# Gate rows in float32r terms, z's halves side by side, and a table of pauses in a two-block transformer kernel

### Which function is being tuned?

```python
# first block: mLSTM gates (4 heads), then the FFN
w = exp(b_t - b_s + i_s - m_t)            # decay of a chunk, from gate rows over 256 tokens
h = num / max(abs(den), exp(-m_t))
x = x + (silu(conv(u[..., :2816])) * u[..., 2816:]) @ w_down     # z @ w_down: 256 x 2816 by 2816 x 1024
x = rmsnorm(x, norm_final_g)
# second block: gated delta rule (8 heads), from log-decays g and beta
g = cumsum(g)
decay = where(tril, exp(g[:, None] - g[None, :]), 0)
a_mat = strict_tril((k * beta) @ k.T * decay) + eye
sol = triangular_solve(a_mat, [v * beta, k * beta * exp(g)])
o = (q * exp(g)) @ S + tril(q @ k.T * decay) @ v_new
# between them: sliding-window, cross- and stick-breaking attention, and
mod = silu(c) @ w_ada + b_ada             # modulation, 1024 x 3072 and the like
```

### What was edited?

The `HOLD` table gives, for each named step, how many dense quarters it is put off (a step that isn't in the table keeps its one, new places have none); `pause` replaces `yield`. The modulation pieces get a similar hold. `zhi` and `zlo` become halves of one tile, so for 14 of the 16 down units hi by hi and lo by hi are one matmul of 512 columns, and VectorE adds the two halves. The decay rows are split once into two float32r terms on partitions 0 to 7 and 32 to 39 of a zeroed tile, and one float32r matmul of 512 columns per head takes the place of two in float32. The mLSTM rows are read from a tile of 128 partitions that is zeroed at the start. The sums for the final norm (`dacc`) come one dense quarter later.

```diff
+HOLD = {
+    ('ada', 10, 0): 1, ('ada', 10, 1): 2, ('ada', 105, 0): 0, ('ada', 105, 1): 1, ('ada', 122, 0): 2, ('ada', 17, 0): 1,
...
+    ('stick', 20, 4, 0): 1, ('stick', 4, 2): 2, ('window', 0, 1): 2, ('window', 1, 0): 3, ('window', 1, 3): 2,
...
+}
+def pause(*tag, say=None, usual=1):
+    for _ in range(HOLD.get(tag, usual)):
+        yield say
...
+            if not self.carried:
+                self.hold = HOLD.get(("ada", k, 0), 0)
             self.carried += [(k, 0), (k, 1)]
...
+        elif k in range(self.at("down"), self.at("qkva")):
+            self.hold = HOLD.get(("ada", k, 1), 1)
+        else:
+            self.hold = HOLD.get(("ada", k, 1), 0)
...
-        if self.carried:
+        self.hold -= 1
+        if self.carried and self.hold < 0:
             self.ada_part()
...
             if c < 7:
-                add("dacc", c)
+                later(lambda: add("dacc", c))
...
             add("g_neg")
+            add("g_zero")
             add("g_a", 2)
-            yield
+            yield from pause("gdn_gates", 3)
             add("g_m", 2)
+            add("g_hi")
+            add("g_lo")
...
-        zhi = sb("zhi", [P, FC, T], F32R, pf)
-        zlo = sb("zlo", [P, FC, T], F32R, pf)
+        zz = sb("zz", [P, 2, FC, T], F32R, pf)
+        zhi, zlo = zz[:, 0, :, :], zz[:, 1, :, :]
...
+                    act.activation(decay[0:8, 0:T], R2[:, T:2 * T], ACT.Copy)
+                    act.activation(decay[0:8, T:2 * T], R2[:, 0:T], ACT.Copy).then_inc(*tick("g_hi"))
...
+            own.mark(v.memset(wide[:, :], 0.0))
...
+                        bank = bank_of("down", 2 * n + 1)
+                        if n < 7:
+                            own.mark(v.tensor_tensor(x[:, n, :], bank[:, T:2 * T], x[:, n, :], ALU.add))
+                            e.wait_ge(*own.last)
+                        v.tensor_tensor(x[:, n, :], bank[:, 0:T], x[:, n, :], ALU.add).then_inc(*tick("res"))
...
+                elif kind == "g_zero":
+                    v.memset(decay.bitcast(F32), 0.0).then_inc(*tick("g_zero"))
+                elif kind == "g_lo":
+                    e.wait_ge(*on("g_hi"))
+                    low(decay[32:40, 0:T], R2[:, T:2 * T], decay[0:8, 0:T])
+                    low(decay[32:40, T:2 * T], R2[:, 0:T], decay[0:8, T:2 * T]).then_inc(*tick("g_lo"))
...
-                    turns = ("hh", "hl", "lh") if fresh else ("hh", "lh", "hl")
+                    twin = name == "down" and n < 14
+                    turns = ("bh", "hl") if twin else ("hh", "hl", "lh") if fresh else ("hh", "lh", "hl")
...
+                            if half == "bh":
+                                t.matmul(bank.rearrange("p (h t) -> p h t", h=2), wh[:, c, :], zz[:, :, k0 + c, :],
+                                         start=part == 0 and k0 == 0 and c == 0, stop=False, skip_group_check=True)
+                                continue
...
-                    t.matmul(bank[:, 0:T], selh, R2[0:4, 0:T], start=True, stop=False, skip_group_check=True)
-                    t.matmul(bank[:, T:384], selh, R2[0:4, P:T], start=False, stop=False, skip_group_check=True)
+                    t.matmul(bank[:, 0:T], selh, wide[:, 0:T], start=True, stop=False, skip_group_check=True)
+                    t.matmul(bank[:, T:384], selh, wide[:, P:T], start=False, stop=False, skip_group_check=True)
...
-                    selh = C("ident", h, h + 1, p=8).broadcast_to([8, P])
+                    selh = CR("two")[:, h:h + 1].broadcast_to([P, P])
...
-                    t.matmul(bank[:, 0:T], selh, R2[:, T:2 * T], start=False, stop=False, skip_group_check=True)
-                    t.matmul(bank[:, T:2 * T], selh, R2[:, 0:T], start=False, stop=True, skip_group_check=True).then_inc(*tick("d_dec"))
+                    t.matmul(bank, selh, decay, start=False, stop=True, skip_group_check=True).then_inc(*tick("d_dec"))
...
-                        ins = t.matmul(ps[4 + 2 * (n_ % 2)][:, n * P:(n + 1) * P], C("ident", h, h + 1, p=8).broadcast_to([8, P]), R2[:, P:T],
+                        ins = t.matmul(ps[4 + 2 * (n_ % 2)][:, n * P:(n + 1) * P], CR("two")[:, h:h + 1].broadcast_to([P, P]), decay[:, T + P:2 * T],
```

More of the change, by code:

```diff
@@ L53 @@
 CONR = {}
-NCONR = _place(CONR, [("ident", 128), ("strict", 128), ("incl", 128), ("dist", 256)])
+NCONR = _place(CONR, [("ident", 128), ("strict", 128), ("incl", 128), ("dist", 256), ("two", 8)])
 def constants():
@@ L97, in constants @@
     r = np.concatenate([i == j, np.where(i >= j, -BIG, 0.0), np.where(i > j, -BIG, 0.0),
-                        np.where((dist >= 0) & (dist < 128), -dist, -far)], 1)
+                        np.where((dist >= 0) & (dist < 128), -dist, -far),
+                        (i % 32 == np.arange(8)[None, :]) & (i < 40)], 1)
     return c, r.astype(np.float32)
@@ L183 @@
     "g_m": "gate_dve", "g_col": "gate_dve", "g_c3": "gate_dve", "g_neg": "gate_dve", "g_abs": "gate_act",
-    "g_exp": "gate_act",
+    "g_exp": "gate_act", "g_hi": "gate_act", "g_lo": "gate_dve", "g_zero": "gate_dve",
     "w_qk": "win_pe", "w_tp": "win_pe", "w_av": "win_pe", "w_max": "win_dve", "w_norm": "win_dve",
@@ L205 @@
 }
+HOLD = {
+    ('ada', 10, 0): 1, ('ada', 10, 1): 2, ('ada', 105, 0): 0, ('ada', 105, 1): 1, ('ada', 122, 0): 2, ('ada', 17, 0): 1,
+    ('ada', 17, 1): 3, ('ada', 22, 0): 1, ('ada', 22, 1): 2, ('ada', 25, 0): 1, ('ada', 25, 1): 2, ('ada', 28, 1): 1,
+    ('ada', 31, 0): 1, ('ada', 31, 1): 2, ('ada', 41, 1): 1, ('ada', 8, 0): 1, ('ada', 96, 1): 1, ('cross', 0, 0): 2,
+    ('cross', 20, 2): 2, ('cross', 4, 2): 3, ('gdn', 0, 0): 3, ('gdn', 0, 2): 0, ('gdn', 16, 0): 3, ('gdn', 16, 1): 3,
+    ('gdn', 21, 2): 1, ('gdn', 22, 0): 2, ('gdn', 22, 3): 0, ('gdn', 23, 3): 1, ('gdn', 5, 2, 1): 2, ('gdn', 5, 2, 3): 1,
+    ('gdn', 6, 2, 3): 2, ('gdn', 6, 2, 5): 0, ('gdn', 6, 3, 6): 1, ('gdn', 9, 2): 2, ('mem_norm', 3): 2, ('mlstm', 0, 0): 0,
+    ('mlstm', 0, 2): 2, ('mlstm', 1, 0): 2, ('mlstm', 1, 2): 2, ('mlstm', 1, 3): 0, ('mlstm', 2, 3): 2, ('mlstm', 20, 2): 1,
+    ('mlstm', 21, 3): 1, ('stick', 0, 0): 0, ('stick', 0, 3): 0, ('stick', 20, 1, 0): 1, ('stick', 20, 3, 0): 1,
+    ('stick', 20, 4, 0): 1, ('stick', 4, 2): 2, ('window', 0, 1): 2, ('window', 1, 0): 3, ('window', 1, 3): 2,
+    ('window', 2, 0): 0, ('window', 2, 1): 0, ('window', 20, 0, 1): 1, ('window', 20, 3, 0): 1, ('window', 20, 3, 1): 1,
+    ('window', 3, 1): 2, ('window', 4, 0): 2, ('window', 4, 2): 0, ('window', 6, 2): 1, ('window', 6, 3): 2,
+}
+def pause(*tag, say=None, usual=1):
+    for _ in range(HOLD.get(tag, usual)):
+        yield say
 class Plan:
@@ L220, in __init__ @@
         self.unit, self.part = next(self.turns)
-        self.limit = 0
+        self.limit = self.hold = 0
         self.loaded_free = set()
@@ L452, in mlstm_gates @@
         def mlstm_gates():
-            yield
+            yield from pause("mlstm_gates", 0)
             add("g_tp", 1)
             add("g_abs", 1)
-            yield
+            yield from pause("mlstm_gates", 1)
             add("g_a", 1)
-            yield
+            yield from pause("mlstm_gates", 2)
             add("g_m", 1)
-            yield
-            yield
+            yield from pause("mlstm_gates", 3)
+            yield from pause("mlstm_gates", 4)
             add("g_ctp", 1)
@@ L469, in mem_norm @@
                 add("sq", "mem", i)
-                yield
-            yield
+                yield from pause("mem_norm", 0)
+            yield from pause("mem_norm", 1)
             self.flush_lows()
             add("mones")
-            yield
+            yield from pause("mem_norm", 2)
             add("rs", "mem")
-            yield
+            yield from pause("mem_norm", 3)
             while ("mv!", 0) not in self.done:
@@ L484, in window @@
             if j != 2:
-                yield
+                yield from pause("window", 0, j)
             add("w_qk", j)
@@ L489, in window @@
                 add("w_exp", j, hh)
-                yield
+                yield from pause("window", 1, j)
                 if j == hh == 0:
@@ L493, in window @@
                     add("v_cp")
-            yield
+            yield from pause("window", 2, j)
             for hh in range(2):
@@ L497, in window @@
                 add("w_sc", j, hh)
-            yield
-            yield
+                yield from pause("window", 20, j, hh, usual=0)
+            yield from pause("window", 3, j)
+            yield from pause("window", 4, j)
             for hh in range(2):
@@ L502, in window @@
                 add("w_ptc", j, hh)
-            yield
-            yield
+            yield from pause("window", 5, j)
+            yield from pause("window", 6, j)
             add("w_av", j)
@@ L510, in mlstm @@
             add("m_wexp", h)
-            yield
+            yield from pause("mlstm", 0, h)
             add("m_qk", h)
+            yield from pause("mlstm", 20, h, usual=0)
             add("m_mul", h)
+            yield from pause("mlstm", 21, h, usual=0)
```

(119 more changed lines are left out.)

### What does the profiler show before the change?

The page is one execution under the profiler, slowest core; times in us unless marked ns, Lnnn a source line. Parts: engine busy times, 40 slices in busy tenths (PEclk is TensorE's granted clock), DMA queues, the critical chain, the costliest instruction groups (busy, mean ns, idle before and its releaser), DMA issues.

```text
span 838.4 us, 16939 instructions
## 1 busy us (share of the span) xinstructions
PE 797.8 (95%) x7070; PEld 739.4 (88%) x7070; DVE 643.8 (77%) x1299; ACT 493.0 (59%) x1013; POOL 0.2 (0%) x4
## 2 busy tenths in 40 slices
PE   8989999999999999999998798999999899999998
PEld 7878889999999999999996687888898789978898
DVE  6688988896788889978778777867867678955474
ACT  6687555354547566655547646374755456576782
POOL 0000000000000000000000000000000000000000
PEclk9999999999999999999999899999999999999999
DMA  8734755766455566547793222321324247854211
GB/s 313 319 107 149 263 200 188 277 235 242 151 201 167 202 236 244 204 145 244 258 348 116 101 102 102 101 102 51 107 98 155 98 151 259 294 201 151 86 67 52
DMA packets 23405, 148.52 MB, mean 177 GB/s; under 512 B 2848, under 2 KB 3488, under 8 KB 7328
## 3 DMA queue, kind: packets, MB, share of 16 engines
q1 hardware_dynamic: 23328, 147.43, 49.8%
HBM read 146.37 MB, written 1.05 MB: 176 GB/s over the span
## 4 chain that ended last, share of the span: by engine, by line
PE 70%; DVE 19%; ACT 8%; issue 2%; DMA 1%; SPq 0%; ACTq 0%; DVEq 0%
PE ps L2126 52%; DVE wlo L1550 5%; DVE raw L1572 3%; PE pp L2389 1%; DMA raw<-wst 1%; DVE tmp L1547 1%; PE pp L2409 1%; PE pp L2368 1%; PE pp L2336 1%; PE pp L2327 1%; DVE mqk L1547 1%; DVE vt L1547 1%; PE pp L2304 1%; ACT whi L1154 1%; PE pp L2404 1%
## 5 line engine op out<-in xcount | busy, mean ns | idle before, releaser
L1550 DVE TENSOR_TENSOR wlo<-raw,whi 128x512 fp32r<-128x512 f32 (+2 forms) x436 | 274.3, 658 | 15.0 <-ACT whi L1154 14.5
L1154 ACT ACTIVATE whi<-raw 128x512 fp32r<-128x512 f32 (+2 forms) x436 | 239.3, 600 | 2.8 <-DMA raw<-wst 2.8
L2126 PE MATMUL ps<-p0hi,whi 128*128 128x256 f32 x1136 | 192.5, 291 | 2.6 <-ACT p0hi L1212 0.7
L2126 PE MATMUL ps<-p0hi,wlo 128*128 128x256 f32 x1136 | 180.2, 280 | 4.6 <-DVE wlo L1550 4.5
L2126 PE MATMUL ps<-p0lo,whi 128*128 128x256 f32 x1136 | 180.1, 280 | 1.1 <-DVE p0lo L1550 0.9
L2126 PEld LDWEIGHTS ps<-p0hi,whi 128*128 128x128 f32 x1136 | 153.9, 189 | 16.3 <-issue 9.9
L2126 PEld LDWEIGHTS ps<-p0hi,wlo 128*128 128x128 f32 x1136 | 152.4, 188 | 6.7 <-DVE wlo L1550 6.7
L2126 PEld LDWEIGHTS ps<-p0lo,whi 128*128 128x128 f32 x1136 | 152.9, 188 | 2.0 <-DVE p0lo L1550 1.7
L1572 DVE CUSTOM_DVE_ANT_0 raw<-raw,cact,vc 128x1024 f32<-128x1024 f32 x64 | 81.7, 1277 | 0.0
L1133 ACT ACT_TABLE_LOAD x22 | 28.2, 1283 | 7.0 <-DVE smo L1700 5.9
L2126 PE MATMUL ps<-zhi,wlo 128*128 128x256 f32 x176 | 31.3, 281 | 0.7 <-DVE wlo L1550 0.7
(11 more groups left out here) (368 smaller groups left out, 1229.6 us busy)
## 6 DMA issues: line engine op xcount, KB each, us to landing
raw<-wst SPq DMA_DIRECT2D x124, 1024.0 KB, 5.0
raw<-wsd SPq DMA_DIRECT2D x16, 704.0 KB, 4.2
x<-xT SPq DMA_DIRECT2D x4, 256.0 KB, 4.9
raw<-wst SPq DMA_DIRECT2D x4, 256.0 KB, 5.5
m_x<-memT SPq DMA_DIRECT2D x1, 1024.0 KB, 15.2
outT<-x SPq DMA_DIRECT2D x3, 256.0 KB, 2.3
cact<-cB SPq DMA_DIRECT2D x1, 512.0 KB, 13.6
cst<-con SPq DMA_DIRECT2D x1, 356.0 KB, 10.6
```

What stands on the lines that cost most here:

```text
L1154: act.activation(whi[n % NHL][:, a:b], raw[k % NRAW][:, a:b], ACT.Copy).then_inc(*tick("hi"))
L1550: return v.tensor_tensor(lo, src, hi.bitcast(F32), ALU.subtract)
L2126: ins = t.matmul(o, l, r, start=begins and k0 == 0 and half == "hh" and c == 0 and q == 0, stop=ends and not more and half == turns[2] and ...
```

### What were the times without the change?

| | |
|---|---|
| time, median of 3 | 840.76 us (839.68 to 842.98) |
| profiled execution: its own time / its span | 840.13 us / 838.4 us |
| TensorE matmul (PE) busy | 797.8 us, 95% |
| weight load (PEld) busy | 739.4 us, 88% |
| VectorE (DVE) busy | 643.8 us, 77% |
| ScalarE (ACT) busy | 493.0 us, 59% |
| HBM | 176 GB/s over the span |
| chain of waits, by engine | PE 70%, DVE 19%, ACT 8%, issue 2%, DMA 1% |

### What did the forecast say?

The prediction took TensorE, busy for 95% of the span, to bound the kernel. Its terms summed as 840.8 - 1.7 - 6.5 - 4, about 828.5 us, 8 in 10 between 818 and 838.

### What happened to the run time?

The kernel now needs 2.9% less time.

The kernel after the change takes 817.1 us (median of 4 runs, 815.9 to 819.8) where the kernel before takes 841.7 us (median of 4). The ratio is 0.971, 95% interval 0.969 to 0.973: 2.9% faster, 24.6 us, twice the 12.2 us that were forecast and 0.9 us beyond the low end of the range.

A forecast was written before the change was run, and what follows sets the result against it.

The forecast's parts named there:

- The table: Table of pauses over the whole kernel: moves waits; given 4 us of the 40.6 us that TensorE idles.
- The rows: Decay products and later row product: one float32r matmul per head replaces two float32 instructions, removing 6 to 7 us.
- The wide z: Down stage: each merged 512-column matmul drops a fixed part of about 0.01 us; 154 of them save 1.7 us.
- The padded mLSTM rows: mLSTM rows read from the padded tile: they stream the same columns, so at most 1 us.
- The way to a slower end: Put-off modulation steps hold raw weight buffers longer, loads start late, TensorE waits for weights: about 847 us; slower 0.06.

### Why was the prediction wrong?

The direction was right and the size was half of it. The main cause of the measured outcome is the table of pauses. With the table emptied and every other part of the change kept, the kernel took 840.5 us; with it 817.1 us: it is worth 22 to 23 us there. The table alone on the kernel before gave 829.2 us, 13.6 us less than before.

- **The table, forecast at 4 us: the step that failed.** The prediction saw that TensorE idles 40.6 us and took a tenth of it, without looking at which waits the table's entries sit on. It read the delta stage from 500 to 620 us, where TensorE is busy 114.65 of 120 us; from 450 to 500 us it is busy only 40.98 of 50. One row pointed to more: in the kernel before the first norm of the delta rule waits 4.70 us for ScalarE, with only one dense quarter (the twelve matmuls of a quarter of a weight load, which need nothing from the step) between the norm's squares and its matmuls. The entry that puts it off by three quarters leaves 2.12 us of that wait. With the table emptied, TensorE idles 46.0 us in place of 32.2. Of the 22 us this accounts for 13.8; the rest is inside what the profile counts as busy. 4.2 us of it lie in the norm and delta stretch, where TensorE is busy 208.1 us at a mean granted clock of 0.97 with the table emptied and 203.9 at 0.98 with it; it was not split further.
- **The rows, forecast at 6.5 us: right, under a condition.** With the decay and row products back in plain float32, and all else as after the change, the kernel took 823.9 us, so the float32r rows are worth 6 to 7 us. But with the table emptied, all parts but the table together gave only 2.4 us: in the norm and delta stretch TensorE was busy 5.3 us less than before the change and idle 5.4 us more (213.4 and 20.3 us before, 208.1 and 25.7 then). The prediction counted TensorE's busy time as if the delta stage were bound by it throughout; it counted for most of what it is only once the pauses had shortened the waits.
- **The wide z (one matmul of 512 columns in place of two of 256 in the down projection), forecast at 1.7 us: about 1 us, which the same change took back.** The prediction took the 0.01 us by which a 256-column matmul exceeds its columns for a fixed part of each instruction, which a merged one pays once; 154 times 0.01 is 1.5 and not 1.7. In the down stage after the change a narrow matmul takes 0.12 us and a wide one 0.233, so a wide one saves 0.007 and 154 of them an estimated 1 us: part of the excess grows with the columns. With the pauses in both kernels and all tiles at their old starts, TensorE was busy 67.40 us in the down stretch with the halves of z apart and 66.43 with the wide z. But the change also moves the tiles behind its constants by 32 bytes; that move alone, on the kernel before, took the stretch from 69.6 to 70.7 us. Against the kernel before, whose narrow matmuls take 0.117 us there, nothing is left. The Trainium skill, "TensorE: Matmul & The Clock Gate", section "Wait — 56ns, not 53.3ns?", gives a matmul at the full clock its columns at 2.4 GHz plus about 2.5 ns, by which 256 and 512 columns would take an estimated 0.109 and 0.216 us. This trace does not agree: its float32r matmuls take the 0.12 and 0.233 us above. The down stretch did lose 1.2 us, of which 0.7 us is idle time, and the table alone, with z unchanged, brought the same 68.4 us.
- **The padded mLSTM rows, at most 1 us:** not isolated; their busy time went from 2.8 to 2.4 us in each of two groups and stayed at 1.5 in the third.
- **What the sum lacked altogether:** the cross output and up projections went from 148.5 to 144.4 us with the same 1257 matmuls, 0.7 us of idle time in both. The table alone on the kernel before left them at 148.5; the kernel after with the table emptied had 145.2, so one of the other parts moves it. The starts of the tiles do not explain it: the kernel before, moved by 32 bytes to the new starts, took 149.9 us where 144.4 would follow, and the kernel after, moved back to the old ones, took 152.3 where 148.5 would. What sets it stays open. The sum had nothing for the move itself either: in four other stretches it cost 3.5 us when made in the kernel before, and 3.7 us came back when it was undone in the kernel after.
- **The way to a slower end**, raw weight buffers held longer by put-off modulation steps: it did not come. ScalarE's waits for weights were 2.8 us before and 3.0 after, and TensorE's waits for the low halves of the weights fell from 6.0 to 4.1 us.

### What carries over to other kernels?

Where nothing behind a waiting matmul starts, as on TensorE here, the place of a small step among the dense work can be worth more than its cost: look up the longest waits in front of small steps, and put dense work between a step's producer and its consumer before making the step cheaper. A saving on the busiest engine shows only where that engine is not waiting; here lighter rows paid 6 to 7 us with the waits filled, while everything except the pauses paid 2.4 us without. And price a reordering by the waits it acts on, not by a share of the idle total. A change that moves tiles can shift the pace of matmuls that it does not touch: compare like stretches at like addresses before pricing a cheaper matmul.

### What did the runs show of the hardware?

The pace of an unbroken stream of identical float32r matmuls is not one number. In the up stage 256 columns start every 0.117 us before the change, every 0.113 us after, and every 0.120 us in the kernel after with all tiles moved back to their old starts by an unused tile of 96 bytes; four matmuls each, in the timelines of the kernel before, the kernel after and that third one:

```profile
300.30 0.63 PE L2126 MATMUL ps<-p0hi,wlo 128*128 128x256 f32 x4
300.76 0.63 PE L2126 MATMUL ps<-p0hi,whi 128*128 128x256 f32 x4
```

```profile
300.30 0.62 PE L2192 MATMUL ps<-p0hi,whi 128*128 128x256 f32 x4
300.75 0.62 PE L2192 MATMUL ps<-p0lo,whi 128*128 128x256 f32 x4
```

```profile
300.25 0.64 PE L2193 MATMUL ps<-p0lo,whi 128*128 128x256 f32 x4
300.73 0.64 PE L2193 MATMUL ps<-p0hi,wlo 128*128 128x256 f32 x4
```

Such a pace holds through the whole stage at a granted clock of 1.00. Over the cross output and up projections it is 8 us between the extremes (144.4 and 152.3), more than the float32r rows are worth. In this stretch kernels with the same addresses agree: 148.5 us in the kernel before and with the table alone; 144.4 in the kernel after, 145.2 with its table emptied, 144.3 with its rows in plain float32. A move of tiles that leaves the instructions as they are changes it: 149.9 us where an unused tile of 32 bytes moves the kernel before, 149.9 and 152.3 where one of 32 or 96 bytes moves the kernel after. Each of these is one profiled execution, and no rule for it came out.

The granted clock falls from 2.4 to 1.2 GHz inside the delta stage. Before the change TensorE waited 4.70 us, and the clock stood at half (0.50) while the wait ended and the norm's matmuls ran:

```profile
475.80:482.60 6.80, 4.44 (x9) 2.37 (x9) 1.93 (x3) 6.53 (x10) 0.00 (x0) 0.50 0.09 39
482.60:486.00 3.40, 3.40 (x24) 2.88 (x24) 2.51 (x7) 2.48 (x8) 0.00 (x0) 1.00 0.00 0
```

How much of a run is spent so differs from run to run of one kernel: runs of the kernel before with a mean granted clock of 0.998 took 839.4 and 839.8 us, the one with 0.986 took 846.9 us.
